# Squared-ReLU MLP: block products by seven multiplications for eight, last group's products ahead of the next block's first up products

### What is the reference?

```python
def squared_relu_mlp(h, w1, w2):
    return jnp.square(jax.nn.relu(h @ w1)) @ w2
...
    x = x + ga1 * (jnp.concatenate([hy, ret, att], axis=-1) @ p['w_out'])
    x = x + ga2 * squared_relu_mlp(modulate(x, p['norm2_g'], sh2, sc2), p['mlp_w1'], p['mlp_w2'])
...
        xc = xc + cga2 * squared_relu_mlp(modulate(xc, p['norm2_g'], csh2, csc2), p['mlp_w1'], p['mlp_w2'])
```

### What does the change do?

The down products of two token tiles and two output halves over the two hidden tiles of a block are a 2 by 2 by 2 product of blocks. They are now made from seven products of sums (a Strassen-Winograd scheme) in place of eight: VectorE forms four sums of w2 pieces for each block and four sums of hidden pieces for each pair of token tiles; all seven slots of each are split into high and low parts. A pair's seven products each go to a PSUM bank of their own (3 matmuls each); ScalarE copies the first, VectorE adds the six others up with seven additions, into x or into two shared sums, and GpSimd adds what is shared with four more additions. x starts at zero in the MLP (a memset) and collects the plain sum; the old x is stored to DRAM at the end of the phase before and loaded back, and gate and old x are applied after the last block, tiles 0 to 2 on GpSimd and the rest on VectorE. GpSimd takes over the low part of w1. The w2 rows of a block are loaded when all products of the block before are made, since the sums and the low parts share their place. The order on TensorE: up 0 of the first block ahead of the loop, then in each block up 1, down 0, (up 2,) down of the remaining pairs in a row, and up 0 of the next block.

The core of the diff:

```diff
+            for j, t in enumerate(range(0, n_tiles, 4)):
+                n = min(4, n_tiles - t)
+                if t + n == n_tiles:
+                    sp.wait_ge(done.sem, done[units[-1]])
+                    mlp_first_loads(kit, l, sp)
+                sp.wait_ge(added.sem, added[(t + n - 1, 1)])
+                sp.dma_start(kit.x_dram[t * P:(t + n) * P].rearrange("(t p) n -> p t n", p=P), x[:, t:t + n, :]).then_inc(x_kept.sem, 16)
...
+STEPS = [(0, 0), (5, 1), (3, 4), (4, 2), (1, 5), (2, 3), (6, 6)]
...
+def mlp_w2_rows(kit, l, q, col):
+    w2s, w2_dram = kit.at("w2_sums", [P, 7, 512], 160), kit.io["mlp_w2"][l]
+    first = w2_dram[bass.ds(col, P), :] if col is not None else w2_dram[0:P, :]
+    second = w2_dram[bass.ds(col + P, P), :] if col is not None else w2_dram[P:2 * P, :]
+    q.dma_start(w2s[:, 0:4:3], first.rearrange("p (h n) -> p h n", h=2)).then_inc(kit.sig("mlp_raw2", 16).sem, 16)
+    q.dma_start(w2s[:, 1:3], second.rearrange("p (h n) -> p h n", h=2)).then_inc(kit.sig("mlp_raw3", 16).sem, 16)
...
+    def gated_tile(eng, sem, t):
+        c = int(t >= LAT_TILES)
+        eng.tensor_tensor(x[:, t, :], x[:, t, :], gate[:, c, :], ALU.mult).then_inc(sem.sem, 1)
+        eng.wait_ge(sem.sem, sem[(t, 0)])
+        eng.wait_ge(x_in[t // 4].sem, x_in[t // 4][0])
+        eng.tensor_tensor(x[:, t, :], x[:, t, :], x_old[:, t, :], ALU.add).then_inc(sem.sem, 1)
...
+                sp.wait_ge(down.sem, count(down, b, 0))
+                mlp_w2_rows(kit, l, sp, col)
+            sp.wait_ge(up.sem, count(up, NB, 0))
+            for cond in range(2):
+                sp.dma_start(gate[:, cond, :], kit.gate_dram[l, 1, cond].partition_broadcast(P)).then_inc(g_in.sem, 16)
+            sp.wait_ge(x_kept.sem, kept)
+            for j, t in enumerate(range(0, n_tiles, 4)):
+                n = min(4, n_tiles - t)
+                sp.dma_start(x_old[:, t:t + n, :], kit.x_dram[t * P:(t + n) * P].rearrange("(t p) n -> p t n", p=P)).then_inc(x_in[j].sem, 16)
...
+            def square(b, p):
+                act.wait_ge(relued.sem, count(relued, b, 2 * (p // 2) + 2))
+                act.wait_ge(down.sem, count(down, b, M * (p - 1)))
+                cols = slice(p % 2 * 2 * P, (p % 2 + 1) * 2 * P)
+                for f in range(FT):
+                    act.activation(hs[buffer(b, p)][:, 5 * f:5 * f + 2].rearrange("p a c -> p (a c)"), relu[f][:, cols],
+                                   ACT.Square).then_inc(squared.sem, 1)
+            def high(b, p):
+                act.wait_ge(h_sum.sem, count(h_sum, b, 4 * p + 4))
+                act.activation(hh[buffer(b, p)][:], hs[buffer(b, p)][:], ACT.Copy).then_inc(h_hi.sem, 1)
+            def copy(b, p):
+                act.wait_ge(down.sem, count(down, b, M * p + 1))
+                act.wait_ge(added.sem, count(added, b, 4 * (p - 1)))
+                act.activation(p1[buffer(b, p)][:], ps[:, 4 + M * p % 4, :], ACT.Copy).then_inc(copied.sem, 1)
...
+            def one_block(b, following):
+                positive(b, 0, 0)
+                for i in (2, 3):
+                    act.wait_ge(w_raw[i].sem, count(w_raw[i], b, 16))
+                act.wait_ge(down.sem, count(down, b, 0))
+                act.activation(w2h[:, 0:3], w2s[:, 0:3], ACT.Copy).then_inc(w2_hi.sem, 1)
+                positive(b, 0, 1)
+                square(b, 0)
+                square(b, 1)
+                act.wait_ge(w2_sum.sem, count(w2_sum, b, 4))
+                act.activation(w2h[:, 3:7], w2s[:, 3:7], ACT.Copy).then_inc(w2_hi.sem, 1)
+                high(b, 0)
+                high(b, 1)
+                positive(b, 1, 0)
+                positive(b, 1, 1)
+                copy(b, 0)
+                if n_groups == 2 and following is not None:
+                    w1_high(following)
+                copy(b, 1)
+                for p in (2, 3):
+                    square(b, p)
+                    high(b, p)
+                if n_groups == 3:
+                    positive(b, 2, 0)
+                    positive(b, 2, 1)
+                copy(b, 2)
+                if n_groups == 3 and following is not None:
+                    w1_high(following)
+                copy(b, 3)
+                if n_groups == 3:
+                    square(b, 4)
+                    high(b, 4)
+                    copy(b, 4)
...
+            dve.memset(x[:, 0:n_tiles, :], 0.0).then_inc(zeroed.sem, 1)
+            dve.wait_ge(zeroed.sem, zeroed[0])
+            def weight_sums(b):
+                for i in (2, 3):
+                    dve.wait_ge(w_raw[i].sem, count(w_raw[i], b, 16))
+                for n, (to, p, q) in enumerate(((5, 2, 3), (3, 3, 0), (4, 2, 3), (6, 1, 4))):
+                    if n:
+                        dve.wait_ge(w2_sum.sem, count(w2_sum, b, n))
+                    dve.tensor_tensor(w2s[:, to], w2s[:, p], w2s[:, q], ALU.subtract).then_inc(w2_sum.sem, 1)
+            def weight_low(b, n):
+                slots = (slice(0, 3), slice(3, 7))[n]
+                dve.wait_ge(w2_sum.sem, count(w2_sum, b, 4))
+                dve.wait_ge(w2_hi.sem, count(w2_hi, b, n + 1))
+                dve.tensor_tensor(w2l[:, slots], w2s[:, slots], w2h[:, slots].bitcast(F32), ALU.subtract).then_inc(w2_lo.sem, 1)
+            def hidden_sums(b, p):
+                s = hs[buffer(b, p)]
+                dve.wait_ge(squared.sem, count(squared, b, 2 * p + 2))
+                for k, (to, i, j, op) in enumerate(((2, 1, 6, ALU.add), (1, 0, 1, ALU.subtract), (3, 2, 0, ALU.subtract),
+                                                    (4, 5, 3, ALU.subtract))):
+                    if k:
+                        dve.wait_ge(h_sum.sem, count(h_sum, b, 4 * p + k))
+                    dve.tensor_tensor(s[:, to], s[:, i], s[:, j], op).then_inc(h_sum.sem, 1)
+            def hidden_low(b, p):
+                i = buffer(b, p)
+                dve.wait_ge(h_hi.sem, count(h_hi, b, p + 1))
+                dve.tensor_tensor(hlo[i][:], hs[i][:], hh[i][:].bitcast(F32), ALU.subtract).then_inc(h_lo.sem, 1)
+            def add_up(b, p, between=None):
+                i = buffer(b, p)
+                (c11, c12), (c21, c22) = ([x[:, 2 * p + t, 512 * h:512 * h + 512] for h in range(2)] for t in range(2))
+                dve.wait_ge(added.sem, count(added, b, 4 * (p - 1)))
+                for k, (out, other, n, own) in enumerate(((c11, c11, 1, None), (u2[i][:], p1[i][:], 2, None), (c12, c12, 3, None),
+                                                          (u3[i][:], u2[i][:], 4, 2), (c12, c12, 5, 3), (c22, c22, 5, None),
+                                                          (c21, c21, 6, None))):
+                    dve.wait_ge(down.sem, count(down, b, M * p + n + 1))
+                    if n == 2:
+                        dve.wait_ge(copied.sem, count(copied, b, p + 1))
+                    if own:
+                        dve.wait_ge(summed.sem, count(summed, b, M * p + own))
+                    dve.tensor_tensor(out, other, ps[:, 4 + (M * p + n) % 4, :], ALU.add).then_inc(summed.sem, 1)
+                    if k == 3 and between is not None:
+                        hidden_sums(b, between)
+            with dve.Fori(0, NB // UNROLL) as loop:
+                for b in [(loop, v) for v in range(UNROLL)]:
+                    weight_sums(b)
+                    weight_low(b, 0)
+                    hidden_sums(b, 0)
+                    hidden_sums(b, 1)
+                    weight_low(b, 1)
+                    hidden_low(b, 0)
+                    hidden_low(b, 1)
+                    add_up(b, 0)
+                    add_up(b, 1, 2)
+                    hidden_low(b, 2)
+                    hidden_sums(b, 3)
+                    hidden_low(b, 3)
+                    add_up(b, 2)
+                    if NP == 4:
+                        add_up(b, 3)
+                    else:
+                        add_up(b, 3, 4)
+                        hidden_low(b, 4)
+                        add_up(b, 4)
+            dve.wait_ge(added.sem, count(added, NB, 0))
             dve.wait_ge(g_in.sem, g_in[1])
-
-            def low_w1(b):
+            for t in dve_tiles:
+                gated_tile(dve, by_dve, t)
...
+            def w1_low(b):
                 for i in range(2):
-                    dve.wait_ge(w1_hi.sem, count(w1_hi, b, i + 1))
-                    dve.tensor_tensor(w1l[:, 4 * i:4 * i + 4, :], raw1[:, i], w1h[:, 4 * i:4 * i + 4, :].bitcast(F32),
-                                      ALU.subtract).then_inc(w1_lo.sem, 1)
+                    pool.wait_ge(w1_hi.sem, count(w1_hi, b, i + 1))
+                    pool.tensor_tensor(w1l[:, 4 * i:4 * i + 4, :], raw1[:, i], w1h[:, 4 * i:4 * i + 4, :].bitcast(F32),
+                                       ALU.subtract).then_inc(w1_lo.sem, 1)
+            def add_shared(b, p):
+                i = buffer(b, p)
+                for what, half, h, behind in ((p1[i], 0, 0, 1), (u2[i], 0, 1, 5), (u3[i], 1, 1, 6), (u3[i], 1, 0, 7)):
```

(182 more changed lines are left out.)

43 lines of the change are left out of this document (1 added, 42 removed).

### Where does the old version spend its time?

How to read it: one execution, slowest core, us unless ns; L and a number is a source line. 1 busy time by engine, 2 the same in 40 slices (tenths; PEclk the granted TensorE clock), 3 DMA queues, 4 the chain that set the end, 5 groups by cost and what they waited for, 6 DMA issues and landing times. The chain is left out here.

```text
span 3915.8 us, 53160 instructions
## 1 busy us (share of the span) xinstructions
PE 3633.8 (93%) x19584; PEld 3052.4 (78%) x19584; DVE 2121.0 (54%) x3713; ACT 1412.3 (36%) x2831; POOL 1400.5 (36%) x1268
## 2 busy tenths in 40 slices
PE   7979998999679899999999899989997989999997
PEld 3668997777667688888888679978886768888886
DVE  5468535666676444444444574356675645444544
ACT  3341124666513522222222411246672252222222
POOL 1122133555100055444554421436630005445554
PEclk8989987999889999999999899879998999999999
DMA  5255201001313111111101162010014311111111
GB/s 208 93 174 183 94 10 35 12 8 40 150 63 152 44 44 32 32 43 43 43 28 37 70 200 83 11 32 11 6 39 167 151 44 54 54 43 43 54 54 48
DMA packets 153895, 266.96 MB, mean 68 GB/s; under 512 B 8968, under 2 KB 122777, under 8 KB 151290
## 3 DMA queue, kind: packets, MB, share of 16 engines
q1 hardware_dynamic: 143452, 212.38, 16.3%
q0 software_dynamic: 6352, 46.01, 3.1%
q10 hardware_dynamic: 3920, 6.29, 0.5%
HBM read 229.10 MB, written 33.59 MB: 67 GB/s over the span
## 5 line engine op out<-in xcount | busy, mean ns | idle before, releaser
L3063 POOL TENSOR_TENSOR x<-x,mlp_tmp 128x512 f32<-128x512 f32 x576 | 785.6, 1397 | 1324.0 <-DVE mlp_tmp L3044 1319.2
L3044 DVE TENSOR_TENSOR mlp_tmp<-psum,gate 128x512 f32<-128x512 f32 x576 | 391.8, 689 | 273.1 <-POOL x L3063 194.6
L152 PE MATMUL psum<-act_hi,w_hi 128*128 128x512 f32 (+1 forms) x1280 | 472.5, 369 | 14.1 <-DVE w_lo L3022 14.1
L153 PE MATMUL psum<-act_lo,w_hi 128*128 128x512 f32 (+1 forms) x1280 | 472.2, 369 | 0.0
L154 PE MATMUL psum<-act_hi,w_lo 128*128 128x512 f32 (+1 forms) x1280 | 471.9, 369 | 0.0
L152 PE MATMUL psum<-w_hi,hidden_hi 128*128 128x512 f32 x1152 | 449.9, 391 | 0.0
L153 PE MATMUL psum<-w_lo,hidden_hi 128*128 128x512 f32 x1152 | 448.4, 389 | 0.0
L154 PE MATMUL psum<-w_hi,hidden_lo 128*128 128x512 f32 x1152 | 448.2, 389 | 0.0
L3036 DVE TENSOR_TENSOR hidden_lo<-square,hidden_hi 128x512 fp32r<-128x512 f32 x160 | 102.3, 640 | 591.8 <-ACT hidden_hi L3008 591.8
L1981 DVE TENSOR_REDUCE att_max<-psum 128x1 f32<-128x512 f32 (+2 forms) x272 | 217.3, 799 | 261.9 <-PE psum L154 261.8
L3000 ACT ACTIVATE relu<-psum 128x512 f32<-128x512 f32 x160 | 88.9, 555 | 665.9 <-PE psum L154 665.9
(11 more groups left out here) (385 smaller groups left out, 8242.4 us busy)
## 6 DMA issues: line engine op xcount, KB each, us to landing
w_raw<-in_mlp_w SPq DMA_DIRECT2D x128, 512.0 KB, 3.8
side_w<-in_w_ada SPq DMA_DIRECT2D x40, 1024.0 KB, 6.3
w_raw<-in_w_in SPq DMA_DIRECT2D x32, 512.0 KB, 4.8
hy_ahead<-in_hy_ahead POOLq DMA_DIRECT2D x8, 2048.0 KB, 12.5
open_tab<-in_hy_ahead POOLq DMA_DIRECT2D x8, 1024.0 KB, 13.5
spec_scratch<-open_staged SPq DMA_DIRECT2D x16, 512.0 KB, 2.7
hy_spec<-spec_scratch SPq DMA_DIRECT2D x16, 512.0 KB, 3.6
hy_back<-in_hy_back POOLq DMA_DIRECT2D x2, 4096.0 KB, 29.7
```

The lines of the kernel that those rows point to most:

```text
L152: pe.matmul(out, lhs[0], rhs[0], start=start, stop=False)
L153: pe.matmul(out, lhs[0], rhs[1], start=False, stop=False)
L3044: dve.tensor_tensor(tmp[:, j % 2, :], ps[:, 4 + j % 4, :], gate[:, int(t >= LAT_TILES), 512 * h:512 * h + 512], ALU.mult).then_inc(gated.s ...
L3063: pool.tensor_tensor(a, a, tmp[:, j % 2, :], ALU.add).then_inc(added.sem, 1)
```

### What were the times without the change?

| | |
|---|---|
| time, median of 3 runs | 3913.89 us (3913.44 to 3917.47) |
| the profiled execution's own time | 3917.63 us |
| its span | 3915.8 us |
| granted TensorE clock, mean | 0.952 |
| TensorE matmul busy | 3633.8 us (93%), 19584 matmuls |
| VectorE busy | 2121.0 us (54%) |
| ScalarE busy | 1412.3 us (36%) |
| GpSimd busy | 1400.5 us (36%) |

### Faster or slower?

Slower: a run takes 7.6% more time than it did.

The changed kernel takes 4211.71 us (median of 4 runs, 4210.81 to 4212.07) against 3915.5 us for the kernel before on the same chip: a ratio of 1.0756, 95% interval 1.0738 to 1.0775. The profiled spans are 4209.9 and 3915.8 us. TensorE has 432 matmuls fewer (19152 for 19584), and yet its mean granted clock falls from 0.952 to 0.919.

The account below looks back on a forecast made before the run. The prediction took TensorE to bound the MLP in the kernel before. It summed 3914, +30 (stalls net of removed matmuls) and +45 (tails) to about 3985 us, range 3935 to 4035.

Parts of the forecast that it names:

- What was removed: TensorE, MLP down products: 15 and 12 fewer matmuls per block in the two layers, 98 us saved over twice 16 blocks.
- The stall: TensorE waits 4 us per block for VectorE's sums, three additions and low part; about +30 us net of removed matmuls.
- the price of the sums: VectorE, next pair's hidden sums: four dependent small operations, estimated at 1.2 us from the 512-wide ones.
- That additions keep up: VectorE's seven additions per pair, 0.59 us each, take 4.1 us, within the 4.8 us of TensorE's seven products.
- The tails: End of each layer, gate and old x on VectorE and GpSimd: 15 to 28 us for 4, about +45 us together.

### Why was the prediction wrong: the wait was foreseen, its length was not?

**The main cause.** In each of the 32 blocks of the MLP TensorE stands still, because the next products' hidden low part is late on VectorE: for 7.0 to 7.25 us in 30 of them and for 4.8 us in the last block of each layer, 225 us in all. The forecast had 4 us per block, 128 us. The low part is late because it stands behind four small sums and three additions in one queue, with no up products left on TensorE to bridge it, and because each small sum waits for a whole GpSimd instruction. With eight up steps of the next block moved into the gap the kernel took 4040 us for 4212, with GpSimd's adds cut to one column (so that part of the result is left out) 4052 us, and with both 3887 us, under the kernel before at 3915 us, with TensorE busy for 199.5 us or more of a stretch of 200 in either layer.

**What was removed: right.** Seven products for eight take 15 matmuls off each block of the first layer and 12 off each of the second, at 0.227 us apiece 98 us. They appear when the wait is gone: with both edits the two MLPs, up to their last matmul, were 82 us shorter than in the kernel before.

**The stall: right in kind, mis-sized.** The forecast let TensorE wait 4 us per block for four dependent small sums of hidden pieces (1.2 us), three additions (1.8 us) and the low part (1.1 us), in a row on VectorE. The step that failed was the price of the sums, estimated from 512-wide operations that read one input from PSUM. The sums take 1.26 us where GpSimd is silent, but 4.76 us in the second layer's row of products and 4.3 us in the first layer's, where GpSimd adds without a pause; the low part behind them takes 1.2 and 1.6 us for 1.1. So the stall was 7.0 to 7.25 us and not 4. The trace of the kernel before had shown the warning, and the prediction even used it for the tails: a split of 1024 columns on VectorE took 1.9 us beside GpSimd and 1.2 alone. It was not applied to the sums of 128 columns, which it hits harder: each of them took as long as a GpSimd instruction. The Trainium skill, page "SBUF — State Buffer", section "Who interferes with whom", says that a VectorE instruction with two SBUF inputs contends with a GpSimd instruction that reads SBUF, that the port pair they share is an exclusive lock, and that the order of issue decides which of the two blocks. The runs agree: with each GpSimd add of 1.3 us made as two of 0.75 us (the kernel took 4158 us) the four sums took 2.73 us, one per GpSimd instruction.

**That additions keep up: right.** The forecast had VectorE's seven additions for a pair of token tiles take 4.1 us, within TensorE's 4.8 us for the products. These additions, which take one input from PSUM, stayed at 673 to 690 ns beside GpSimd, and four in a row took 2.47 us; with GpSimd's adds cut to one column they took 678 to 691 ns. The same section of the Trainium skill says that a VectorE instruction with at most one SBUF input, outside its two-port modes, does not contend with GpSimd; the trace agrees here too.

**Left out: what goes with the stall.** The sum counted the stall alone and put the clock and every other wait at nothing. In the second layer VectorE made the last pair's sums and low part before it emptied PSUM for the pair that had just begun, and at the same time matmuls ran at half clock; TensorE was 10.0 us late by its sixth product (3749.2 us, where 3739.2 would have been in step), 2.7 us more than the stall. In the first layer the slow matmuls were on the path. With TensorE kept busy through the gap by 30 more matmuls per block, whose result is not used, the clock stayed up and the kernel took 4185 us: the first layer gained 29 us, the second none. So the clock's own part is about 29 us; in the second layer it hid behind VectorE. Each block of the first layer also has a second wait, of 1.3 us for ScalarE's copy, some 8 us ahead of the stall: ScalarE makes the copy only behind the high part of a pair whose four sums took 3.3 us beside GpSimd. With GpSimd's adds cut to one column this wait is gone.

**The tails: mis-sized by a third.** For the multiplications by the gate and the additions of the old x behind the last block, 45 us were forecast and 60 measured (32 in the first layer, 28 in the second). The tail was priced as if VectorE's and GpSimd's operations only slowed each other in part; in the trace a 1024-wide step takes 3.2 to 3.4 us on both engines at once, each in turn, against 1.2 us for VectorE alone and 2.4 us for GpSimd alone.

The terms, in us: -98 removed, +225 stalls, +60 tails, +29 clock in the first layer, about +43 for the second layer's later products (16 times 2.7), about +23 of waits for the copy (16 times 1.45, from start to start). Together they make 282 of the 298 by which the two MLPs grew. The last two terms are read from the trace of the changed kernel and were not each tested alone. The forecast's own terms (3914 for the kernel before, -98, +128, +45) sum to 3989 us, put down as about 3985. Of the 223 us that are missing from 3989, 97 are the longer stalls, 15 the tails and 95 what the sum left out; 16 stay open. The mis-priced sums reach into the part left out as well: GpSimd's adds cut to one column alone gave back 160 us.

### What carries over to other kernels?

Before work is moved to a queue, add up the chain from the last product that feeds it to the first that needs it, and ask what the consuming engine has to do meanwhile; a busy share of 75% on VectorE said nothing about it here. Price small VectorE operations with both inputs in SBUF by the length of the GpSimd instructions beside them, not by their own width, as these sums of 1.26 us showed with their 4.76 us; give them a place where GpSimd is silent, or shorten GpSimd's instructions. Saved matmuls come back as time only where something else fills the wait: the same arithmetic was 7.6% slower with its products in a row, and 3.1% slower with eight up steps between them.

### What did the runs show of the hardware?

Four dependent VectorE additions of 128 by 128 elements took 1.26 us alone, 2.73 us beside GpSimd instructions of 256 columns and 4.76 us beside those of 512, one per GpSimd instruction; the longest single one took 1382 ns against 283. It goes the other way too: with GpSimd's adds cut to one column, one that ran beside VectorE's low part of 1.09 us took 0.97 us, where others took 0.19 us.

The granted clock fell to half behind a gap of 3.5 us in TensorE's work as well as behind one of 7.1 us. Behind the shorter one it fell at times only after the matmuls had started again (0.23 us apart from 3625.16 us, 0.43 apart from 3626.41 us). The Trainium skill, page "TensorE: Matmul & The Clock Gate", section "What's actually happening", calls the throttled state the default that activity releases; the rows agree with their two levels, 1.00 and 0.50. How much that costs depends on what else is late: keeping the clock up returned 29 us in one layer and nothing in the other.
